# A later start of the gate batches in an expert layer, with their side work re-spaced

## What was changed

The first gate batch moves from block 28 to block 33 (the last stays at 116, so the batches stand closer). The three exponentials of tiles 0, 1 and 2 move from blocks 12, 17 and 24 to 17, 25 and 31; the transposes of tile 1 (`pair_tile(1)`) from block 23 to 29. The first gathers are spread over more blocks: 6 blocks for 5 picks in place of one block for each, and two dots more stand before the even spacing. At the end of the first loop the two loads of gates are issued ahead of the three loads of activations.

```diff
-GATE0, GATE_END = 28, 116
+GATE0, GATE_END = 33, 116
...
-PAIR_AT = {GATE0 - 5: 1, gate_at(5): 2, gate_at(17): 3, gate_at(28): 4}
-EXP_AT = {12: 0, 17: 1, 24: 2, gate_at(10): 3, gate_at(21): 4}
+PAIR_AT = {GATE0 - 4: 1, gate_at(5): 2, gate_at(17): 3, gate_at(28): 4}
+EXP_AT = {17: 0, GATE0 - 8: 1, GATE0 - 2: 2, gate_at(10): 3, gate_at(21): 4}
...
-DOTS_PRE, DOTS_IN, GATHER0 = 14, 102, 14
+DOTS_PRE, DOTS_IN, GATHER0 = 16, 100, 14
...
     if _s < DOTS_PRE + 4:
-        _n = GATHER0 + max(_s - 3, 0)
+        _n = GATHER0 + max(6 * (_s - 3) // 5, 0)
...
-                    load_act(0)
-                    load_g(0)
-                    load_act(1)
-                    load_act(2)
-                    load_g(1)
+                    for f in range(2):
+                        load_g(f)
+                    for m in range(3):
+                        load_act(m)
```

## The computation

```python
q = (xt @ w_query).reshape(n, PEER_HEADS, 2, PEER_KEY_DIM)
s = jnp.einsum('nhpd,hpkd->nhpk', q, sub_keys)
s1, i1 = lax.top_k(s[:, :, 0], 16);  s2, i2 = lax.top_k(s[:, :, 1], 16)
cand = s1[..., :, None] + s2[..., None, :]
cidx = i1[..., :, None] * 128 + i2[..., None, :]
top, pos = lax.top_k(cand.reshape(n, 8, 256), 16)
eidx = jnp.take_along_axis(cidx.reshape(n, 8, 256), pos, axis=-1)
gates = jax.nn.softmax(top, axis=-1)
act = gelu(jnp.einsum('nd,nhed->nhe', x, expert_u[eidx]))
y = jnp.einsum('nhe,nhed->nd', gates * act, expert_v[eidx])
```

## Baseline

| | us |
|---|---|
| median of three runs | 1956.38 (1954.53 to 1957.37) |
| the profiled execution's own time | 1956.38 |
| span of its profile | 1954.6 |
| busy: TensorE / VectorE / GpSimd / ScalarE | 1824.2 / 1439.1 / 935.2 / 658.1 |
| one block of the first loop on TensorE | 4.54 |
| one gate batch on TensorE | 1.36 |
| one low part on GpSimd (L792) | 2.43 |

### One profiled run, no edit

The page is one execution under the profiler, slowest core; times in us unless marked ns, Lnnn a source line. Parts: engine busy times, 40 slices in busy tenths (PEclk is TensorE's granted clock), DMA queues, the critical chain, the costliest instruction groups (busy, mean ns, idle before and its releaser), DMA issues.

```text
span 1954.6 us, 29855 instructions
## 1 busy us (share of the span) xinstructions
PE 1824.2 (93%) x11654; PEld 1765.0 (90%) x11654; DVE 1439.1 (74%) x2630; ACT 658.1 (34%) x1046; POOL 935.2 (48%) x676
## 2 busy tenths in 40 slices
PE   5999577877989999999999999999999999999998
PEld 4999566765989999999999999999999999999997
DVE  4797787665449999999986665634778778888753
ACT  4444211112033344334343333333333333333332
POOL 2899898000000057676877676773334333333100
PEclk9999698875989999999999999999999999999999
DMA  7221100000652147798998999999999999999831
GB/s 198 81 66 53 49 1 1 1 1 6 175 164 67 66 146 263 249 303 295 310 315 290 303 307 316 314 302 382 343 353 398 349 358 338 359 343 342 323 126 36
DMA packets 190861, 424.87 MB, mean 217 GB/s; under 512 B 11188, under 2 KB 119248, under 8 KB 180473
## 3 DMA queue, kind: packets, MB, share of 16 engines
q1 hardware_dynamic: 153409, 287.99, 42.6%
q0 software_dynamic: 37312, 134.97, 19.6%
HBM read 361.28 MB, written 62.06 MB: 217 GB/s over the span
## 4 chain that ended last, share of the span: by engine, by line
PE 70%; DVE 24%; issue 3%; ACT 2%; DMA 1%; POOL 1%; SPq 0%; DVEq 0%; ACTq 0%; POOLq 0%
PE psum L1188 30%; PE psum L1167 20%; PE psum L855 7%; PE psum L1155 3%; PE psum L850 3%; PE psum L943 2%; DVE junk L2053 2%; DVE WR L1569 1%; DVE cT L1640 1%; DVE besti L1916 1%; DVE sring L1920 1%; PE psum L1001 1%; DVE besti L1928 1%; DVE qkvT L1680 1%; DVE best L1924 1%
## 5 line engine op out<-in xcount | busy, mean ns | idle before, releaser
L1167 PE MATMUL psum<-xT,WS 128*128 128x416 f32 x3072 | 595.0, 353 | 4.5 <-POOL WS L792 4.2
L1188 PE MATMUL psum<-AR,WS 128*128 128x416 f32 x3072 | 582.0, 351 | 2.6 <-DVE AR L2124 2.6
L1188 PEld LDWEIGHTS psum<-AR,WS 128*128 128x128 f32 x3072 | 575.5, 188 | 9.0 <-DVE AR L2124 3.0
L1167 PEld LDWEIGHTS psum<-xT,WS 128*128 128x128 f32 x3072 | 572.0, 188 | 10.5 <-POOL WS L792 6.0
L792 POOL TENSOR_TENSOR WS<-RAWP,WS 128x1024 fp32r<-128x1024 f32 x128 | 310.0, 2433 | 480.5 <-ACT WS L1469 379.5
L783 POOL DMA_INDIRECT rowg<-in_expert_v,idx x128 | 181.1, 1415 | 318.3 <-DVE acc L2067 310.4
L855 PE MATMUL psum<-xT,WR 128*128 128x280 f32 (+1 forms) x1968 | 261.2, 295 | 2.7 <-DVE xT L1595 2.7
L855 PEld LDWEIGHTS psum<-xT,WR 128*128 128x128 f32 x1968 | 258.3, 193 | 3.4 <-DVE xT L1595 3.2
L1479 ACT ACTIVATE WS<-RAWP 128x1024 fp32r<-128x1024 f32 x128 | 135.6, 1059 | 333.2 <-PE psum L1188 333.2
L2117 DVE TENSOR_TENSOR WS<-RAWP,WS 128x1024 fp32r<-128x1024 f32 x128 | 156.5, 1223 | 115.7 <-ACT WS L1479 115.7
L1506 ACT ACTIVATE actA<-psum 128x416 f32<-128x416 f32 x128 | 66.3, 518 | 404.9 <-PE psum L1167 404.7
(11 more groups left out here) (333 smaller groups left out, 1840.5 us busy)
## 6 DMA issues: line engine op xcount, KB each, us to landing
RAWP<-in_expert_u SPq DMA_DIRECT2D x64, 1024.0 KB, 6.5
RAWP<-in_expert_v SPq DMA_DIRECT2D x64, 1024.0 KB, 8.3
act_dram<-actA SPq DMA_DIRECT2D x128, 208.0 KB, 4.3
gate_dram<-gblk SPq DMA_DIRECT2D x26, 1024.0 KB, 10.3
act<-act_dram SPq DMA_DIRECT2D x64, 416.0 KB, 8.6
Gt<-gate_dram SPq DMA_DIRECT2D x16, 1664.0 KB, 9.8
RAW<-in_w_in SPq DMA_DIRECT2D x8, 1024.0 KB, 5.4
RAW<-in_w_query SPq DMA_DIRECT2D x8, 1024.0 KB, 5.6
```

What stands on the lines that cost most here:

```text
L1167: last = mm(bank[e % 2][:, 0:TD], ws(e)[:, pw, kt * P:(kt + 1) * P], xT[:, px, kt, TSP:TPE], start=(kt == 0 and i == 0), stop=(kt == KT - ...
L1188: last = mm(bank[dt][:, 0:TD], ws(NK + e)[:, pw, dt * P:(dt + 1) * P], AR[:, e % 4, pa, :], start=(e == 0 and i == 0), stop=(e == NK - 1 a ...
```

## Expected

The prediction took TensorE to bound this stretch. Its terms, -2.9 + 9 + 3 + 2.5 + 1, summed to +12.6 us, giving 1969 us, range 1960 to 1977.

## On the chip

The edit cost 0.68% of the run time.

| | before | after |
|---|---|---|
| median, us | 1956.88 (1954.53 to 1958.14, 4 runs) | 1971.79 (1969.54 to 1973.37, 4 runs) |
| ratio after to before, 95% interval | | 1.0068 [1.0042, 1.0094] |
| the profiled execution's own time, its span | 1956.38, 1954.6 | 1965.2, 1963.5 |
| first loop: its first matmul to the first of the second loop | 664.12 | 679.97 |
| second loop, 3072 matmuls | 581.97 | 575.29 |

The change makes the kernel 0.7% slower. The loss arises in the first loop, which is 15.85 us longer in the trace.

The account below looks back on a forecast made before the run.

Parts of the forecast that it names:

- the step that carried the forecast: First loop, block 27: late exponential holds VectorE some 25 us, gather 13 waits for dot 9, TensorE stalls about 9 us.
- 818.6: Block 27: forecast time of its low part, from dot 9's end near 815, a 1 us gather and 2.4 us.
- The strongest counter-argument: First loop: enough gathered rows and GpSimd blocks ahead, no low part late; about 1953 us; faster given 0.10.
- The 3 us at block 29: Block 29: gather 15 waits for dot 11, so the block comes some 3 us late.
- The clock term: Matmuls behind a TensorE wait: a wait of this kind costs some 1.6 us more in clock; 2.5 in the sum.
- the sum: Whole kernel: -2.9 + 9 + 3 + 2.5 + 1 = +12.6 us, giving 1969 us.
- The denser batches: Gate batches 10 to 14: 83 blocks for 52, not 88, shrink VectorE's slack, adding 1 us.
- the prediction's two terms together: Gate batches: 2.9 us removed at the first batches, 1 us added around batches 10 to 14.
- The reordered loads: Before the second loop: taken as free, as ScalarE was busy until 1349.

## Afterwards

### Why the prediction was right, and where its terms were off

**The main cause, and the step that carried the forecast, held.** The exponential of tile 1 moved from block 17 to block 25 in ScalarE's order. VectorE had reached the weights that need it at 783 us and stood 24.2 us (forecast: some 25). Dot 9, the dot product that frees the buffer for the gather of pick 13, ended at 813.8 (forecast 815); GpSimd had waited 19.2 us ahead of that gather; the low part of block 27 stands behind it, and TensorE went on at 819.2 (forecast 818.6) after a wait of 10.2 us (forecast 9). With this exponential at block 18 and all else as changed, the first loop was 13.8 us shorter, of the 15.85 us that the change added to it, and the kernel took 1.0013 of the time before, interval [0.9990, 1.0036]. With the exponential late and the gathers of picks 13 to 19 moved to later blocks, VectorE stood the same 24.2 us and TensorE had no wait at block 27: the gather in GpSimd's order was the link. That got only 5.7 us back, since VectorE's lag then showed at the first gate batches.

**That 818.6 came so close is partly luck.** The prediction's terms, 815 for the end of dot 9, 1 us for the gather and 2.4 for the low part, give 818.4. Dot 9 ended 1.2 us sooner than assumed, and the gather took 2.76 us in place of 1. The trace before has the same 2.76 us for this gather:

```profile
793.24 2.76 POOL L783 DMA_INDIRECT rowg<-in_expert_u_rows,idx  x1 [3.69 <-DVE sdot L2053]
```

**The strongest counter-argument**, that GpSimd would be enough blocks ahead for no low part to be late, **failed** on size. GpSimd ended its low part of block 26 at 794.9, and TensorE ended that block at 809.1: a lead of 14.2 us, some three blocks. The 19.2 us of waiting, the gather and the low part used it up and 10.2 us more.

**The 3 us at block 29 did not come.** The prediction had the low part of block 29 late as well, behind the gather that waits for dot 11. GpSimd did wait 2.3 us for that dot, but TensorE's block 27 ran late and slow (7.07 us in place of 4.54), and the low part of block 29, ready at 829.2, was in time for TensorE at 831. At the usual pace, by an estimate from these rows, TensorE would have wanted it at 828.3 and waited 0.9 us: the slow clock behind the first wait hid a second wait that was small in any case.

**The clock term fitted the wait that was forecast.** The prediction took some 1.6 us of slower matmuls behind a wait, from the one wait of 2.6 us in the trace before, and put 2.5 us into the sum, without saying how. Behind the 10.2 us it was 2.5 us. Another 2.3 us came behind the 4.75 us at block 47, a wait that the sum held at 1 us.

**The denser batches were the step that failed.** The prediction took 2.9 us off for the waits at the first two batches and put 1 us on batches 10 to 14, from the shrinking mean distance. The waits at the first two batches did go. But 6.1 us of waits came at blocks 46 and 47, and the 2.3 us of slow matmuls behind, where the kernel before had lost 1.3 us at blocks 43 and 46. The fault was to argue by the mean: batches 8 and 9 now fall on neighbouring blocks, some 5.9 us apart on TensorE, where VectorE needs 11.0 us from one to the next, as a heavy step of the top-k lies between them. Before, with the same 11.0 us on VectorE, they lay two blocks apart and TensorE waited 0.99 us. With the later batches alone the wait at the second of them was 4.5 us, though VectorE had stood for TensorE before it, and the first loop was 2.35 us longer than before, where the prediction's two terms together made it 1.9 us shorter. The wait at block 46 did not come with the later batches alone and stayed with the exponential early; which of the other parts makes it was not tested.

**The reordered loads** made no difference where the prediction looked: with the old order TensorE's wait ahead of the second loop was the same 2.62 us, and the kernel was not faster.

So the sum, 12.6 us, came near the 14.9 us between the medians and the 15.85 us of the first loop with errors that partly cancel: 3 us that did not come, against 7.4 us too little at the denser batches, their slow matmuls counted in.

### What to carry to other kernels

When a piece of work moves later in one engine's order, list who waits for it and what stands behind that waiter in its own order, down to the engine that sets the end: here a 0.3 us exponential held VectorE, then a gather on GpSimd, then the weights of TensorE. A wait that has no deadline of its own costs only through what is queued behind it, so keep such a gather behind the work with the nearer deadline; here that alone gave back 5.7 of the 12.7 us lost at block 27, and the early exponential all of them. Check spacing at the pair of pieces that comes closest, against the heaviest step that falls between them, and not by the mean.

### What the runs showed of the hardware

The granted clock after a wait. Stretches of 1 us of the profile after, columns as above:

```profile
819.00:820.00 1.00, 0.77 (x2) 0.75 (x3) 1.00 (x1) 0.00 (x0) 0.84 (x2) 0.50 0.48 193
...
823.00:824.00 1.00, 1.00 (x5) 0.95 (x4) 1.00 (x1) 0.00 (x0) 0.51 (x1) 0.50 0.99 385
824.00:825.00 1.00, 1.00 (x6) 0.97 (x5) 0.96 (x2) 0.00 (x0) 0.00 (x0) 0.69 0.75 299
825.00:826.00 1.00, 1.00 (x7) 0.99 (x6) 0.86 (x3) 0.00 (x0) 0.15 (x1) 1.00 0.04 16
```

After the idle 10.2 us TensorE resumed at 0.50, its level of 1.2 GHz, and at 825 it was at 1.00, 2.4 GHz, again. A microsecond at 0.50 touches five matmul records in these rows, and one at 1.00 seven. The Trainium skill, "TensorE: Matmul & The Clock Gate", in its part on the HAM clock gate, says that the array's default is the half rate and that activity releases it; the trace agrees with the 0.50 and the 1.00 above.

What a wait costs behind it was not fixed. Behind waits of 4.5 to 4.8 us a block of 24 matmuls took 6.36, 6.72, 6.86, 7.07 and 7.46 us in the five traces that have one, where it takes 4.78; behind 1.73 us it took 4.81. Behind the same 2.62 us ahead of the second loop the granted clock fell to 0.50 in the kernel before and in the changed one, and stayed at 1.00 in the kernel with the gathers moved to later blocks. So the 1.6 us that the prediction read behind one wait is one of several values.

The exponential came 1.31 us after ScalarE's operation before it (806.03 to 807.34), of which the table load is 1.28. The Trainium skill, "ScalarE: Activation LUTs", section "What ACT_TABLE_LOAD costs", gives the same 1283 ns for the load but a total of about 2.66 us for a switch of tables with a drain; here the trace has no such drain between load and exponential, and the measurement decides.

Not settled: what sets the pace of the second loop, 187.3 or 189.4 ns per matmul at the same granted clock of 1.00 for nearly all of it. In three of the later traces it changed within one execution: TensorE waited again, for 0.53 to 2.56 us, behind the 528th matmul, and the other 2544 took 475.15 or 475.16 us, 186.8 ns each. Two of these three have the old order of the loads, so the old order alone does not set the slower pace.
